# Expert weight loads of a fp32 MoE encoder: one issuing queue or two

**Trace summary.** One profiled execution on the slowest core, in us unless ns is written; L12 is line 12 of the kernel. 1 busy time (PEld: TensorE's weight loads), 2 busy tenths in 40 slices (PEclk: granted clock), 3 DMA queues, 4 the chain that ended last, 5 costly groups with the idle time before them and its releaser, 6 DMA issues.

```text
span 1828.3 us, 21467 instructions
## 1 busy us (share of the span) xinstructions
PE 1708.1 (93%) x8903; PEld 1439.6 (79%) x8903; DVE 1239.1 (68%) x1008; ACT 1041.0 (57%) x934; POOL 30.9 (2%) x39
## 2 busy tenths in 40 slices
PE   7698999997999699999999999998999999999986
PEld 6467999986887678788788999996887878877865
DVE  4755545456555578888788645444888888888884
ACT  4454444346444367677677544344777777776764
POOL 1000000000000100000000000000000000002000
PEclk9798999998999889999999999999999999999998
DMA  8704555553650289999999755555999999999960
GB/s 280 279 30 148 186 182 177 195 173 117 215 196 26 84 306 364 351 377 370 327 367 367 274 186 183 187 183 196 351 366 354 378 366 365 371 337 393 367 228 23
DMA packets 190494, 467.33 MB, mean 256 GB/s; under 512 B 7566, under 2 KB 7616, under 8 KB 190368
## 3 DMA queue, kind: packets, MB, share of 16 engines
q1 hardware_dynamic: 183472, 440.62, 68.0%
q0 software_dynamic: 5680, 20.75, 3.1%
q10 hardware_dynamic: 1216, 4.21, 0.6%
HBM read 449.82 MB, written 15.73 MB: 255 GB/s over the span
## 4 chain that ended last, share of the span: by engine, by line
PE 86%; DVE 7%; ACT 3%; issue 2%; DMA 2%; SPq 0%; ACTq 0%; DVEq 0%
PE ps L1298 26%; PE ps L1300 26%; PE ps L1299 26%; PE ps L1284 4%; DVE wlo L384 2%; ACT whi L377 2%; PE ps L1581 1%; PE ps L1356 1%; DVE xn L884 1%; DMA raw<-in_moe_w_down 1%; DVE h L886 1%; DMA raw<-in_moe_w_gate 1%; PE ps L1292 0%; DVE arena L871 0%; DVE xTl L852 0%
## 5 line engine op out<-in xcount | busy, mean ns | idle before, releaser
L384 DVE TENSOR_TENSOR wlo<-raw,whi 128x2048 fp32r<-128x2048 f32 (+1 forms) x422 | 956.5, 2270 | 437.2 <-ACT whi L377 436.6
L377 ACT ACTIVATE whi<-raw 128x2048 fp32r<-128x2048 f32 (+1 forms) x422 | 800.0, 1898 | 438.6 <-PE ps L1300 421.7
L1298 PE MATMUL ps<-wlo,fr_arena 128*128 128x512 f32 (+1 forms) x1428 | 573.1, 401 | 23.1 <-issue 16.3
L1300 PE MATMUL ps<-whi,fr_arena 128*128 128x512 f32 (+1 forms) x1428 | 567.3, 397 | 3.1 <-issue 3.1
L1299 PE MATMUL ps<-whi,fr_arena 128*128 128x512 f32 (+1 forms) x1428 | 567.4, 397 | 0.0
L1298 PEld LDWEIGHTS ps<-wlo,fr_arena 128*128 128x128 f32 x1428 | 270.9, 190 | 92.3 <-issue 21.4
L1300 PEld LDWEIGHTS ps<-whi,fr_arena 128*128 128x128 f32 x1428 | 270.5, 189 | 65.6
L1299 PEld LDWEIGHTS ps<-whi,fr_arena 128*128 128x128 f32 x1428 | 270.9, 190 | 62.0
L1298 PE MATMUL ps<-xTl,whi 128*128 128x256 f32 x896 | 254.6, 284 | 2.4 <-DVE xTl L852 2.4
L1300 PE MATMUL ps<-xTh,wlo 128*128 128x256 f32 x896 | 254.4, 284 | 0.0
L1299 PE MATMUL ps<-xTh,whi 128*128 128x256 f32 x896 | 254.4, 284 | 0.0
(11 more groups left out here) (179 smaller groups left out, 874.3 us busy)
## 6 DMA issues: line engine op xcount, KB each, us to landing
raw<-in_moe_w_gate SPq DMA_DIRECT2D x112, 1024.0 KB, 5.7
raw<-in_moe_w_up SPq DMA_DIRECT2D x112, 1024.0 KB, 6.2
raw<-in_moe_w_down SPq DMA_DIRECT2D x112, 1024.0 KB, 5.6
raw<-in_dil_w_qkv SPq DMA_DIRECT2D x18, 1024.0 KB, 5.2
raw<-in_ffn_w_gate SPq DMA_DIRECT2D x14, 1024.0 KB, 5.1
raw<-in_ffn_w_up SPq DMA_DIRECT2D x14, 1024.0 KB, 5.1
raw<-in_ffn_w_down SPq DMA_DIRECT2D x14, 1024.0 KB, 4.9
raw<-in_ple_w_gate SPq DMA_DIRECT2D x8, 1024.0 KB, 5.0
```

What stands on the lines that cost most here:

```text
L377: act.activation(whi[:, n % SPLIT, 0:w], raw[:, n % RAW, 0:w], ACT.Copy).then_inc(whi_ok, 1)
L384: dve.tensor_tensor(wlo[:, n % SPLIT, 0:w], raw[:, n % RAW, 0:w], whi[:, n % SPLIT, 0:w].bitcast(F32), ALU.subtract).then_inc(split_ok, 1)
L1298: pe.matmul(out_, lh, rl, start=start, stop=False, skip_group_check=True)
L1300: return pe.matmul(out_, ll, rh, start=False, stop=stop, skip_group_check=True)
```

**Timings so far.**

| | us |
|---|---|
| median of 3 runs | 1839.04 (1828.47 to 1840.98) |
| profiled execution, its own time | 1830.09 |
| its span in the trace | 1828.3 |
| PE busy | 1708.1 (93%) |
| DVE busy | 1239.1 (68%) |
| ACT busy | 1041.0 (57%) |
| granted TensorE clock, mean | 0.97 |

**Computes.**

```python
def moe_swiglu(a, w_router, w_gate, w_up, w_down):
    ...
    logits = jnp.einsum('nd,de->ne', af, w_router, preferred_element_type=jnp.float32)
    top_logits, top_idx = lax.top_k(logits, TOP_K)          # TOP_K = 2 of N_EXPERTS = 8
    gates = jax.nn.softmax(top_logits, axis=-1)
    ...
    def expert_block(args):
        xb, e = args
        return (jax.nn.silu(xb @ w_gate[e]) * (xb @ w_up[e])) @ w_down[e]
    ...
```

**Modification.** The loads of odd chunks from `C_MOE` on are issued by ACT, on ACT's own DMA queue, right behind the rounding of the chunk three before; they wait for the same count of `split_ok`. SP issues all others. Buffers, waits of other engines and the arithmetic stay.

```diff
+        def by_act(n):
+            return n >= C_MOE and n % 2 == 1
+
...
             w = width_of(n)
             act.activation(whi[:, n % SPLIT, 0:w], raw[:, n % RAW, 0:w], ACT.Copy).then_inc(whi_ok, 1)
+            later = n + RAW - 2
+            if later < len(chunks) and by_act(later):
+                load(act, later, *chunks[later])
...
-            for n, (source, tiles, width) in enumerate(chunks):
-                load(sp, n, source, tiles, width)
+            for n in range(len(chunks)):
+                if not by_act(n):
+                    load(sp, n, *chunks[n])
```

**Forecast.** In the light experts PE (busy 217 of 220 us) and the DMA engines (share 1.00) were both taken as near their end. 1839 + 0 to 8 steady + 7 boundary gave about 1850 us, range 1828 to 1892.

**After the run.** New time over old: 1.0065, so slower.

The changed kernel takes 1842.95 us (median of 20 runs, 1833.05 to 1856.32) against 1831.13 us (20 runs, 1824.39 to 1840.98) for the kernel before: ratio 1.0065, 95% interval 1.0044 to 1.0085, some 12 us slower. The median of three shown ahead of the prediction (1839.04) lay 8 us above the one of twenty; the spans of the two profiled executions are 1828.3 and 1836.7 us.

The account below looks back on a forecast made before the run.

Parts of the forecast that it names:

- A second queue has little to give, as PE waits for no loads.: Light experts: ACT waited 9.7 us for weights in 360 us, so at most some 20 us to gain over the experts.
- An odd load goes out 3 us later, behind the end of a rounding.: Odd expert loads: issued 8.7 us before the end of their own rounding instead of about 11.7, as SP issues the next.
- Both transfers land after about 7.4 us, and a rounding slips by half a microsecond.: Two 1 MB loads sharing the DMA engines: landing 7.4 us, against 6.8 us available to an odd chunk.
- The loop is at balance, so steady stretches lose 0 to 8 us.: Light experts' load-and-rounding loop: 11.2 to 11.8 us against 11.6 us for four chunks, so steady loss of nothing to 1%.
- Each of seven boundaries costs 1 to 2 us, because the DMA must catch up with less lead.: After each of seven expert boundaries: one buffer less of lead costs perhaps 1 to 2 us; 7 us entered in the sum.
- The issue fits in ACT's idle time.: ACT in light experts: 0.37 us of issue in every second chunk fits in its idle 28%.
- Two queues keep the engines fuller: 1822 us.: Rival, whole kernel: fuller DMA engines end the 10 us waits, time about 1822 us; faster by over 1% given 0.07.

**Why the time came out as it did.**

**The main cause.** The change slows the kernel by 0.65% (1842.95 against 1831.13 us) because one load an expert, that of its fifth chunk, goes out some 4.2 us later. Its transfer then fills the DMA engines at the moment when PE branches over the code of the full expert and waits for its next block of instructions, which comes by DMA. PE's branch begins 9.9 to 10.5 us behind the same instructions in both kernels. The block began to move 1.0 us behind it before and 3.2 to 3.5 us behind it after, and the branch took 3.3 to 4.4 us before and 5.6 to 5.9 us after. So PE stalls about 2 us at each of five boundaries between light experts (0.7 us at one and nothing at four before), and at two of them its clock then stands at 1.2 instead of 2.4 GHz, for 3.4 and 6.8 us (3.4 us at one before).

With only these 7 loads moved to ACT and 329 left on SP the kernel took 1848.69 us against 1830.50 (ratio 1.0076, 1.0047 to 1.0105); with these 7 put back and the 161 others on ACT it took 1833.46 (1.0026, 1.0000 to 1.0051). With the choice of the expert's form fixed when the kernel is built, so that PE, ACT and DVE have no jumps there, the late issue cost at most one of the five boundaries anything.

That the block, on the DMA queue q8, is PE's is inferred, from much. In 25 stalls in six kernels PE's first matmul started 2.0 to 2.1 us behind the block's landing; PE has 83% of the instructions that the trace counts (17806 of 21467) and q8 82% of the megabytes in instruction queues; and without the jumps q8 brought 71 instead of 87 blocks. The Trainium skill says in "Runtime: NRT & Kernel Launch", section "Instruction fetch mechanics", that each engine's instruction memory is refilled in 16 KiB blocks over a DMA queue of its own, and that a taken branch out of the blocks at hand forces a fetch. The trace agrees: 1.43 MB in 87 packets are 16.4 KB each, and the branch took at least 3.3 us where it leapt over the full expert's code and 0.07 us where it did not. How the block queues behind the weights inside the DMA engines no trace shows. That it waits for the fifth load's transfer is read from the times: that load was issued 1.1 us ahead of the branch, and in the run with only 7 loads moved it made 95% of the packets between the branch and the block (507 of 532, at the first boundary).

**The number.** 1850 us was forecast from a base of 1839, 11 us more than before. Measured were 11.8 us more, on a base of 1831. That the sizes agree is luck: the seven boundaries were put in at the least of their 1 to 2 us, 7 us in all, and five of them cost 14.6 in the traces, for another reason than the one given.

**"A second queue has little to give, as PE waits for no loads."** Right. PE was busy 217.0 of 220 us in a light stretch before, and nothing got faster.

**"An odd load goes out 3 us later, behind the end of a rounding."** Mis-sized. The forecast put the old issue at 11.7 us ahead of the end of the chunk's own rounding, while five chunks of 2.9 us less a split of 2.29 are 12.2; and the new issue was placed wrongly. ACT's queue issues at the start of the rounding, not at its end: in the trace the rounding starts at 752.05 us and the issue at 752.08. In the same place the load had gone out at 754.71 us before, which is 750.7 on the scale of the later trace (4.0 us earlier there), so it is only 1.4 us later. Over an expert's end ACT is busy with gathered rows and rounds nothing, and there the delay is 4.2 us. This exception carried the cost.

**"Both transfers land after about 7.4 us, and a rounding slips by half a microsecond."** Near: 8.2 us median (5.7 before). ACT's waits for weights rose from 10.5 to 53.5 us between 640 and 1740 us.

**"The loop is at balance, so steady stretches lose 0 to 8 us."** Held, near its lower end: in the light experts PE does a seventh of an expert's work, a slice, every 17.2 us before and after, but for three slices of 17.4 to 18.4 us after (and one of 21.9 before). Without the jumps the changed kernel was still 6 us above the unchanged one by the medians (1812.34 and 1806.00), with overlapping intervals; whether a few microseconds of steady loss are real is open.

**"Each of seven boundaries costs 1 to 2 us, because the DMA must catch up with less lead."** The place was right, the reason failed. Five boundaries cost 2.3 to 3.5 us each, 14.6 in all, and those into and out of the full expert nothing (281.6 and 281.5 us, 50.4 and 50.3 us). PE was not short of weights there: the chunk it needed had been split more than three microseconds earlier. It was short of instructions: with all loads on SP's queue, the odd ones issued as late, ACT waited only 9.0 us for weights in all and the loss was the same (1842.72 us).

**"The issue fits in ACT's idle time."** Not contradicted. With all loads issued by ACT, twice as many, the kernel took 1845.24 us, 2.3 us above the change, inside the intervals.

**"Two queues keep the engines fuller: 1822 us."** Did not happen: 360 GB/s in a light stretch against 362.

**What to carry to other kernels.**

Where engines jump in their code, instruction blocks travel over the same DMA engines as the data: look what traffic stands there when they are needed, and issue a load early enough to be over by then. Moving an issue to a compute engine's stream ties it to that engine's irregular work: read its delay at the worst place of the loop, not in the steady part. And where the row of a wait names an engine, count which buffer the waiting instruction needs; a wait of 2.13 us "for wlo" was none. The row of the branch instruction, 5.9 us long where it had been 4.4, shows the wait for instructions directly.

**What the hardware showed that was not expected.**

- A block of 16 KB of instructions began to move 1.0 us behind PE's branch when the engines were nearly free, and 3.1 to 3.5 us behind it when a 1 MB load had been issued 1.1 to 1.2 us ahead of the branch, with one weight queue as with two. It made no difference that in the run with seven moved loads the engines had been nearly idle for 2 us shortly before the branch.
- PE's branch over the full expert's code took 3.3 to 4.4 us in the kernel before at the five boundaries between light experts, and 0.07 us where it was not taken.
- Loads that alternate between two queues landed in 8.2 us (median), where SP's queue alone with nearly the same times of issue gave 7.6 us, and ACT's queue alone 5.2 us; the kernel's time hardly followed (1842.95, 1842.72 and 1845.24 us).
- Within each kernel the time went with the mean granted clock: the changed kernel ran from 1833.05 us at 0.974 to 1856.32 us at 0.961, the kernel before from 1822.57 us at 0.976 to 1841.67 us at 0.964.
- Fixing the choice of the expert's form when the kernel is built, instead of jumps on three engines, was worth 24 us (1806.00 against 1830.45 us; ratio 0.985, 0.9796 to 0.9904).
